# Hybrid two-layer trunk on eight cores: norm chunks spread over the next tile, earlier x loads for the next stage, sums of squares on GpSimd

## The diff under test

- First mixer: of the eight `norm_h` of tile t+2, two stay at the end of tile t, the other six go behind or between the first evictions of tile t+1 (`later_h`); VectorE's `tm` are spread in the same way.
- First handover: x of the feed-forward stage's first tile is loaded quarter by quarter as its places come free (`ff_first`), issued at the start of the last tile; its squares, mean matmul and scaling stand earlier in the programs of the engines.
- Second mixer: the seven additions of squares of each later tile run on GpSimd instead of VectorE; the squares, first spread over the end of one tile and the start of the next, stand in pairs at k = 0, 1, 4, 5 of one tile; the mean matmul moves from k = 4 to 6 (but in tile 0), and the chunks behind it follow later.
- Second handover: other places in memory (two buffers change theirs) let x of the last stage's first tile be loaded from the last tile but one on; its squares, sums and mean matmul stand at k = 2 to 7 of the last tile, ahead of that tile's output projection, and its multiplications alternate with the eight output updates.
- Weights of the feed-forward stages and of the second mixer are loaded into other slots, in an order that follows which slot comes free first.

```diff
@@ -231,7 +231,7 @@
         hid_p2 = view(G0, [128, 10, TT], BF16)
         hid_p3 = view(Q0, [128, 2, TT], BF16)
         xas = [[view(144 * KB, [128, 8, TT], F32), view(160 * KB, [128, 8, TT], F32)],
-               [view(128 * KB, [128, 8, TT], F32), view(160 * KB, [128, 8, TT], F32)]]
+               [view(160 * KB, [128, 8, TT], F32), view(128 * KB, [128, 8, TT], F32)]]
         fh = view(176 * KB, [128, 8, TT], BF16)
         fqa = view(176 * KB, [128, 3, TT], F32)
         fqb = view(182 * KB, [128, TT], BF16)
@@ -242,8 +242,8 @@
         giv = view(199.25 * KB, [128, TT], F32)
         gqa = view(192.25 * KB, [128, 3, TT], F32)
         gqb = view(198.25 * KB, [128, TT], BF16)
-        M1S = [[WC, WH, WB, WV, WO0, WO1, 10, 11], [2, 7, 8, 10, 6, 0, 12, 13]]
-        M2S = [[WF, WG, WQ, 9, 12, 13, 14, 15], [11, 4, 5, 9, 15, 1, 3, 14]]
+        M1S = [[WV, WC, WH, WB, WO0, WO1, 10, 11], [2, 7, 8, 10, 6, 5, 12, 13]]
+        M2S = [[WF, WG, WQ, 9, 12, 13, 14, 15], [11, 4, 0, 9, 15, 1, 3, 14]]
         fw1 = [[slot_view(k, "k") for k in M1S[l]] for l in range(2)]
         fw2 = [[slot_view(k, "w") for k in M2S[l]] for l in range(2)]
...
@@ -269,7 +269,7 @@
         ym = view(112 * KB, [128, 8, TT], BF16)
         gv = view(128 * KB, [128, 8, 512], F32)
         xm = view(144 * KB, [128, 8, TT], F32)
-        t1m = view(168 * KB, [128, 2, TT], F32)
+        t1m = view(124 * KB, [128, 2, TT], F32)
         mhs = [view(176 * KB, [128, 8, TT], BF16), view(9 * SLOT, [128, 8, TT], BF16)]
         st6 = view(184 * KB, [128, 4, 16], F32)
         mv = view(184.25 * KB, [128, 4, 2], F32)
...
@@ -410,6 +411,14 @@
             f_w1(1, v1, 2)
             w.wait_ge(f1_ps, 8 * 32)
             f_w1(1, v1, 3)
+            for t in range(2, NT):
+                for c in range(1, 8):
+                    w.wait_ge(sq_a, 8 * nid(2, t) + c + 1)
+                    w.wait_ge(sum_p, 7 * (t - 2) + c - 1)
+                    if c == 7:
+                        w.wait_ge(n_ps, nid(2, t) if t > 2 else 0)
+                    e.tensor_tensor(out=mqb if c == 7 else mqa[:, 2, :], in0=mqa[:, c % 2, :], in1=mqa[:, 2, :],
+                                    op=ALU.add).then_inc(sum_p, 1)
             w.wait_ge(n_ps, nid(2, 7) + 1)
             f_w2(1, v2, 0)
             w.wait_ge(mv_ps, 64)
@@ -474,7 +483,20 @@
                 w.wait_ge(out_v, 8 * t + c + 1)
                 store(s, ("st", t, c), xs_d[t, :, c, :], xr[:, s, :])
+            def ff_first(q):
+                p = q
+                w.wait_ge(*((X_ps, NV - 4) if q == 2 else (out_ps, 8 * NT - 8) if q == 3 else (q_ps, NV - 4)))
+                if q < 2:
+                    w.wait_ge(b_ps, NV - 4)
+                for c in (2 * q, 2 * q + 1):
+                    w.wait_ge(*x_out.at["st", 0, c])
+                e.dma_start(out=xas[0][0][:, 2 * q:2 * q + 2, :], in_=xs_d[0, :, 2 * q:2 * q + 2, :]).then_inc(
+                    f_in.next(p, ("fx", 0, 0, q)), 16)
+
             for t in range(NT):
+                if t == NT - 1:
+                    for q in range(3):
+                        ff_first(q)
                 if t >= 1:
                     for c in range(4):
                         if 2 <= t + 1 < NT:
@@ -490,6 +512,8 @@
                 if t >= 1:
                     for c in range(4, 8):
                         out_store(t - 1, c)
+                if t == NT - 1:
+                    ff_first(3)
                 for c in range(4):
                     out_load(t, c)
                 if t + 2 < NT:
@@ -518,8 +542,6 @@
                     store(t % 2 * 4 + q, ("fst", l, t, q), (out_d if l else xs_d)[t, :, 2 * q:2 * q + 2, :],
                           xas[l][t % 2][:, 2 * q:2 * q + 2, :])
-            w.wait_ge(out_ps, 56)
-            ff_load(0, 0)
             for c in range(8):
                 out_store(NT - 1, c)
             for c in range(8):
@@ -586,10 +608,10 @@
                         mnorm_load(t + 2, 1, c)
                     for c in range(4, 8):
                         mnorm_load(t + 2, 1, c)
+                if t == NT - 2:
+                    w.wait_ge(rb_v, 8)
+                    ff_load(1, 0)
                 if t == NT - 1:
-                    w.wait_ge(vna_a, 16)
-                    w.wait_ge(vnd_v, 16)
-                    ff_load(1, 0)
                     for c in range(4, 8):
                         mout_load(t, c)
@@ -611,8 +633,6 @@
             for c in range(8):
                 w.wait_ge(*x_out.at["mst", NT - 1, c])
             for t in range(NT):
-                if t == 0:
-                    w.wait_ge(ym_v, 64)
                 if t + 1 < NT:
                     ff_load(1, t + 1)
                 ff_store(1, t)
...
@@ -901,6 +921,8 @@
                 if nt:
                     F(u + 4)
                 Z(u + 1)
+                if last:
+                    norm_sum(1, 0, fqb)
                 if nt:
                     F(u + 5)
                 I(u + 2)
@@ -911,8 +933,6 @@
                     Gt(u + 5)
                 X(u + 2, 0)
                 X(u + 2, 1)
-                if last:
-                    norm_sum(1, 0, fqb)
                 Tr(u + 3)
                 Sc_(u + 3)
                 conv(C, u + 6)
@@ -1031,14 +1051,14 @@
                     mC(t, k)
                     if t + 1 < NT:
                         mV(t + 1, k)
-                    if k == 4 and t + 2 < NT:
+                    if k == (4 if t == 0 else 6) and t + 2 < NT:
                         norm_sum(2, t + 2, mqb)
+                    if k == 7 and t == NT - 1:
+                        norm_sum(3, 0, fqb)
                 if t + 1 < NT:
                     mU(t + 1, 0)
                 for c in range(8):
                     mO(t, c)
-                    if c == 3 and t == NT - 1:
-                        norm_sum(3, 0, fqb)
             for t in range(NT):
...
@@ -1262,14 +1282,22 @@
                 last = t == NT - 1
                 conv = lambda f, v: f(v) if EARLY_CONV <= v < NV else None
+                def later_h(n, lo, hi):
+                    if 2 <= n < NT:
+                        for c in range(lo, hi):
+                            norm_h(0, n, c, hTs[n % 2][:, c, :], tmp[:, c % 2, :])
+
                 def squares(lo, hi):
                     if t + 2 < NT:
                         for c in range(lo, hi):
                             sq_ring(t + 2, c)
+                later_h(t + 1, 2, 4)
                 kd(u)
+                later_h(t + 1, 4, 6)
                 conv(av, u + 3)
                 sb1(u)
+                later_h(t + 1, 6, 8)
                 tanh(u + 2)
                 sb2(u)
                 ln(u + 2)
@@ -1293,6 +1321,9 @@
                 sb1(u + 1)
                 kd(u + 2)
                 e4(u + 3)
+                if last:
+                    for c in range(3):
+                        fsq(0, 0, c)
                 conv(acc_, u + 4)
                 ek(u + 3)
                 sb0(u + 3)
@@ -1303,28 +1334,31 @@
                 osq_(u + 1)
                 squares(1, 4)
                 if last:
-                    for c in range(8):
+                    for c in range(3, 8):
                         fsq(0, 0, c)
                 iln(u + 1)
                 iex(u + 1)
                 if nt:
                     tanh(u + 4)
                 sb1(u + 2)
+                if nt:
+                    tanh(u + 5)
                 conv(acc_, u + 5)
                 sb2(u + 2)
-                if nt:
-                    ln(u + 4)
-                    tanh(u + 5)
-                osq_(u + 2)
                 if last:
                     norm_ln(nid(1, 0), finv)
                     for c in range(4):
                         f_norm_h(0, 0, c)
+                osq_(u + 2)
                 if nt:
                     silu(u + 4)
                     silu(u + 5)
+                if last:
+                    for c in range(4, 8):
+                        f_norm_h(0, 0, c)
                 kd(u + 3)
                 if nt:
+                    ln(u + 4)
                     e4(u + 4)
                 iln(u + 2)
                 if nt:
@@ -1337,9 +1371,6 @@
                 if nt:
                     vt(t + 1, 0)
                 squares(5, 7)
-                if last:
-                    for c in range(4, 8):
-                        f_norm_h(0, 0, c)
                 sb1(u + 3)
                 if nt:
                     vt(t + 1, 1)
@@ -1371,8 +1402,7 @@
                     e0(u + 5)
                 if t + 2 < NT:
                     norm_ln(t + 2, invB)
-                    for c in range(8):
-                        norm_h(0, t + 2, c, hTs[t % 2][:, c, :], tmp[:, c % 2, :])
+                    later_h(t + 2, 0, 2)
             def f_norm_all(t):
...
@@ -1465,32 +1495,30 @@
                         mut(t, k)
                     if t + 1 < NT:
                         mgv(t + 1, k)
-                    if t and k < 4 and t + 2 < NT:
-                        msq(t + 2, 4 + k)
```

(122 more changed lines are left out.)

7 lines of the change are left out of this document (removed).

## The computation

```python
for layer in range(2):
    h = rmsnorm(x, norm_mix_g[layer]) * (1.0 + sc1) + sh1
    if layer == 0:
        p = h @ w_in0                                   # 1024 x 3584
        a_b, a_c, a_h, b_q, b_f, b_i, b_g = split(p)
        y_a = short_conv_mixer(a_b, a_c, a_h, conv_w, conv_b)
        y_b = hgrn2_mixer(b_q, b_f, b_i, b_g, lower_bounds[0], hg_gain)
        y = concat(y_a, y_b) @ w_out0
    else:
        z = gelu(h @ w_in1 + b_in1)                     # 1024 x 2048, halves u and v
        y = spatial_gating_mixer(z, ln_g, ln_b, w_s, b_s) @ w_out1
    x = x + g1 * y
    h = rmsnorm(x, norm_ffn_g[layer]) * (1.0 + sc2) + sh2
    x = x + g2 * (square(relu(h @ w_ff1[layer])) @ w_ff2[layer])
return rmsnorm(x, final_g)
```

## The kernel as it stood

| | |
|---|---|
| time, median of 3 runs | 3046.0 us (lowest 3040.24) |
| profiled execution's own time | 3052.39 us |
| its span on the slowest core | 3050.8 us (cores 3013.8 to 3050.8) |
| TensorE busy with matmuls | 2774.4 us, 91% |
| VectorE / ScalarE / GpSimd busy | 1422.1 / 1267.8 / 80.1 us |
| mean granted TensorE clock | 0.972 |

### Its profile

How to read it: one execution, slowest core, us unless ns; L and a number is a source line. 1 busy time by engine, 2 the same in 40 slices (tenths; PEclk the granted TensorE clock), 3 DMA queues, 4 the chain that set the end, 5 groups by cost and what they waited for, 6 DMA issues and landing times. The chain is left out here.

```text
span 3050.8 us, 37930 instructions; the slowest of 8 cores (3013.8 to 3050.8 us)
## 1 busy us (share of the span) xinstructions
PE 2774.4 (91%) x14229; PEld 1275.4 (42%) x14229; DVE 1422.1 (47%) x2609; ACT 1267.8 (42%) x2020; POOL 80.1 (3%) x99
## 2 busy tenths in 40 slices
PE   3688889895999999999998888886999999999998
PEld 1334444442444444444443434343444444444443
DVE  2567677776232333233232667674243344344343
ACT  4567777775132232232133555543233233233232
POOL 1000000000000000000000000000000000000000
PEclk9899999997999999999999999998999999999999
DMA  9744543429761231231257354448610110110100
GB/s 178 112 115 114 121 108 99 109 77 191 136 122 28 63 76 28 63 79 32 56 113 126 100 163 148 160 145 187 117 56 1 56 56 1 56 56 1 56 28 28
DMA packets 171121, 271.49 MB, mean 89 GB/s; under 512 B 11072, under 2 KB 84544, under 8 KB 170944
## 3 DMA queue, kind: packets, MB, share of 16 engines
q1 hardware_dynamic: 86480, 194.61, 20.0%
q0 software_dynamic: 84464, 74.45, 17.4%
HBM read 276.37 MB, written 67.11 MB: 113 GB/s over the span
## 5 line engine op out<-in xcount | busy, mean ns | idle before, releaser
L627 PE MATMUL ps<-sb_arena 128*128 128x512 bf16 (+3 forms) x13185 | 2724.7, 368 | 150.7 <-ACT sb_arena L1068 62.7
L627 PEld LDWEIGHTS ps<-sb_arena 128*128 128x128 bf16 (+1 forms) x13185 | 1229.5, 99 | 1607.7 <-issue 236.5
L1524 DVE TENSOR_TENSOR sb_arena<-sb_arena 128x512 bf16<-128x512 bf16 (+4 forms) x1266 | 682.3, 554 | 947.0 <-ACT sb_arena L1068 852.5
L1068 ACT ACTIVATE sb_arena<-ps 128x512 bf16<-128x512 f32 (+1 forms) x705 | 412.2, 595 | 1141.1 <-PE ps L627 1086.7
L1068 ACT ACTIVATE sb_arena<-sb_arena 128x512 f32<-128x512 f32 (+5 forms) x721 | 383.5, 561 | 340.8 <-DVE sb_arena L1524 120.8
L1527 DVE SCALAR_TENSOR_TENSOR sb_arena<-ps,sb_modc,sb_arena 128x512 f32<-128x512 f32 x384 | 284.8, 747 | 428.6 <-PE ps L627 420.7
L1069 ACT ACTIVATE sb_arena<-sb_arena,sb_modc,sb_s1c 128x512 bf16<-128x512 f32 x256 | 196.8, 807 | 128.5 <-DVE sb_arena L1524 114.9
L1066 ACT ACT_TABLE_LOAD x112 | 143.7, 1283 | 5.9 <-PE ps L627 2.9
L1524 DVE TENSOR_TENSOR sb_arena<-ps,sb_arena 128x512 f32<-128x512 f32 (+1 forms) x128 | 87.4, 685 | 63.1 <-PE ps L627 62.8
L1527 DVE SCALAR_TENSOR_TENSOR sb_arena<-sb_arena,sb_vcol 128x512 f32<-128x512 f32 x128 | 94.8, 745 | 10.0 <-ACT sb_arena L1069 7.6
L1527 DVE SCALAR_TENSOR_TENSOR sb_arena<-sb_arena,ps 128x128 f32<-128x128 f32 x256 | 88.1, 344 | 23.5 <-PE ps L627 18.9
(11 more groups left out here) (42 smaller groups left out, 219.8 us busy)
## 6 DMA issues: line engine op xcount, KB each, us to landing
sb_arena<-x SPq DMA_DIRECT2D x160, 256.0 KB, 5.8
sb_arena<-xs SPq DMA_DIRECT2D x160, 256.0 KB, 3.6
sb_arena<-xs SPq DMA_DIRECT2D x72, 512.0 KB, 6.4
xs<-sb_arena SPq DMA_DIRECT2D x128, 256.0 KB, 3.4
sb_arena<-w_ff POOLq DMA_DIRECT2D x32, 1024.0 KB, 25.8
sb_arena<-ada_w POOLq DMA_DIRECT2D x48, 512.0 KB, 6.0
xs<-sb_arena SPq DMA_DIRECT2D x32, 512.0 KB, 3.1
out<-sb_arena SPq DMA_DIRECT2D x32, 512.0 KB, 2.7
```

Source lines behind the costliest of these rows:

```text
L627: return e.matmul(out, lhsT, rhs, start=start, stop=stop, skip_group_check=skip)
L1068: return w.on(e.activation(out=out, in_=in_, func=func, scale=scale))
L1524: return w.on(e.tensor_tensor(out=out, in0=in0, in1=in1, op=op))
```

## Forecast, written ahead of the run

TensorE, busy 2774.4 of 3050.8 us, was taken as the bound, so only about 276 us idle could be saved. Terms of 15, 19, 12 and 15 us sum to 61, 3046 - 61 = 2985; predicted 2984 us, between 2955 and 3018.

## On the chip

New time over old: 0.9886, so faster.

The changed kernel takes 3015.05 us (median of 4 executions, lowest 3005.7), the kernel before 3047.76 us beside it; the ratio is 0.9886, with a 95% interval from 0.9844 to 0.9928. That is 1.1%, about 35 us.

What follows compares the result with a forecast made beforehand.

Steps and rivals of the forecast that it cites:

- the first term: First handover: x loaded during the tile before leaves the chain TensorE waits for; 15 us of the 23 saved.
- The early load of x at the first handover: First handover: x's transfer leaves the chain, the exchange of squares and sums stays; 15 us of the 23 saved.
- The second wait there: First handover: TensorE's 4.78 us wait after one of 18.39 us; of the two together 15 us was taken as saved.
- The second handover: Load, squares and sums go ahead of the output projection, which covers the rest; of TensorE's 19.79 us wait, 19 us saved.
- The spread norm of the first mixer: First mixer: six of eight scalings move behind or between later evictions; six tiles at some 2 us give 12 us.
- The 2.93 us wait: First mixer tile: TensorE waits for an eviction behind eight scalings on ScalarE; some 2 us saved in each of six tiles.
- The second mixer: Without the sums of squares in VectorE's order, about 3 us saved in each of five tiles, 15 us.
- Both waits on VectorE: Second mixer tile: 2.81 and 3.02 us, where VectorE has sums of squares in its order; about 3 us a tile saved.
- the way to a slower kernel: Second mixer: GpSimd additions slow VectorE or delay the norm; six tiles lose about 12 us each, time about 3072 us.
- The slower side: Whole kernel: slower, chance 0.04; 72 us lost in the second mixer outweigh the other 46, time about 3072 us.

## Looking back

### Why the prediction was right in direction and range, and its gain nearly twice the measured one

The forecast was 2984 us, 62 us less than before, from four terms that add up to 61. The kernel became 1.1% faster, about 35 us. At 3015.05 us it lies inside the range of 2955 to 3018 us, but close to its upper end, and the larger chance, 0.52, had gone to faster by over 2%, which did not come (0.44 had gone to within 2%). The main cause of the gain is the first term, x loaded earlier at the first handover, which took 17 us off the cores in the mean (14 to 21 us each). Two waits that the change itself brought took back much of the rest, one for x in the output updates of the second handover (12.01 us) and one for a moved logarithm in the first mixer (6.23 us); with the cause of the one or the other taken away alone the kernel took 3000.78 or 3000.53 us (ratios 0.9791 and 0.9807, with intervals that still overlap the changed kernel's, so that the waits and not the times show it). Three of the four terms gave less than forecast, and that the range still held their sum is in part luck.

**The early load of x at the first handover (forecast 15 us): right, 17 us.** The forecast took x's transfer out of the chain that TensorE waits for. The stretch takes 256 us on every core instead of 270 to 277. With the load alone put back at its old place it takes 274 us in the mean, and TensorE's wait of 18 us is there again. This is the largest single part of the gain and the only one that all cores have in full. The second wait there, 4.78 us, stayed as 4.48 us.

**The second handover (forecast 19 us, "nearly all of it"): 14 us on an early core, 5 us on the slowest.** The forecast put load, squares and sums of the last stage's first norm ahead of the last tile's output projection. The step that failed was that this projection covers the rest of the norm. VectorE does its eight norm multiplications in turn with the eight output updates, and the fourth update waits 12.01 us for its x on the slowest core; so the last scaling comes late and TensorE stands for 13.75 us. From the gate matmuls to the first feed-forward matmuls, TensorE's three waits add up on an early core (2) to 20.5 us before (1.73 + 17.03 + 1.70) and 6.1 after (3.06 + 2.33 + 0.72), and on the slowest (3) to 24.1 us before (1.73 + 20.65 + 1.71) and 19.1 after (3.06 + 2.33 + 13.75). The wait ahead of the last stage is 8.0 to 13.8 us on the four late cores and 0.7 to 0.9 us on the four early ones; the late cores had been some 11 us behind before it, for a reason that is not shown. Two runs show both links of the chain: with the multiplications ahead of the updates (3001.61 us) the wait is gone on seven cores of eight; with GpSimd's burst of weight loads held back (3000.78 us) no store there is waited for longer than 4.8 us instead of up to 12.7, and the wait ahead of the last stage is 0.7 us on all eight. The Trainium skill, DMA: Bandwidth & Descriptors, "Issuing engines are not separate DMA queues", says that transfers issued by different engines run on the same 16 DMA engines and interleave there; the traces agree, with a wait of 12.7 us for a 256 KB store issued 2.6 us behind GpSimd's burst of 1 MB loads and at most 4.8 us with the burst held back.

**The spread norm of the first mixer (forecast 12 us): its wait went, and a second move in the diff that I passed over took the gain.** The 2.93 us wait for an eviction behind eight scalings is gone. But the change also moves the logarithm of the next tile's first chunk behind two silu evictions and another eviction. That saves table loads (98 instead of 112), and VectorE's scan waits 6.23 us for the logarithm, TensorE 3.17 us behind VectorE. Five tiles take 7.5 us less in the mean of the eight cores, all of it on cores 4 to 7 (412.0 to 396.1 us), whose tiles ran at a lower granted clock in the one profile of the kernel before; on cores 0 to 3 they took 394.7 us before and 395.5 after. So it is not shown that the change gained anything here. With the logarithm alone put back, the five tiles take 387.7 us, on cores 0 to 3 too: 7 us less than before there, where the forecast had some 10 for five tiles.

**The second mixer (forecast 15 us, 3 us a tile): right in kind, about 1.8 us a tile.** Between the mean matmuls of tiles 3 and 7 a tile went from 53.9 to about 52.1 us. Both waits on VectorE, 2.81 and 3.02 us, are gone or below 1.4 us. In exchange the mean matmul waits 1.32 us for the last addition on GpSimd, and matmuls of the next tile wait 3.87 to 5.30 us for the last scaling, since the whole norm now ends later. I had named this late norm as the way to a slower kernel, at 12 us lost in each tile; it came, but cost less than the change gained. GpSimd's slow additions, 1324 ns each against 684 ns on VectorE, are the smaller part of it: on VectorE, at the same places, they leave tiles of 51.1 us. That the late places of the norm cause the 4 to 5 us is read from the traces; no run moved the norm earlier. Second mixer and second handover together saved 20.6 us in the mean of the cores, of 34 forecast.

The forecast also took TensorE's busy time as fixed. In the two profiles it fell by 8 us in the mean of the cores (2765.6 to 2757.4 us), with a mean granted clock of 0.971 before and 0.977 after. The slower side was not near: TensorE had no more work than before, and the largest new wait, 13.75 us, stood where more than that had gone.

### What to carry to other kernels

Price a removed wait by what ends next at the same place: list the other inputs of the engine that was waiting, and when each arrives on the slowest core, before taking the whole wait as saved. Look for a gain in the mean of the cores on every core, since a few disturbed cores can make it up. Read every moved line of a diff as a change of its own; one logarithm behind two evictions cost as much as the spread norm gave. Where an engine works through two streams in turn, a late operand of one stream holds up the other, so the urgent stream goes first; and in this kernel bulk loads that weren't needed soon were best held until short stores and loads on the critical path had landed.

### What the runs showed of the hardware

Additions on GpSimd lengthen some VectorE operations. Groups of the second mixer from 1700 to 2020 us on core 3 (count, busy us, mean ns, idle before), with the additions on GpSimd:

```profile
L1552 DVE TENSOR_TENSOR sb_arena<-sb_arena 128x512 bf16<-128x512 f32 x52 | 42.6, 818 | 1.7 <-ACT sb_arena L1089 1.7
...
L1552 DVE TENSOR_TENSOR sb_arena<-ps,sb_arena 128x512 f32<-128x512 f32 x51 | 35.2, 691 | 50.5 <-PE ps L647 50.4
```

and with them on VectorE:

```profile
L1544 DVE TENSOR_TENSOR sb_arena<-sb_arena 128x512 bf16<-128x512 f32 x55 | 37.6, 684 | 2.1 <-ACT sb_arena L1081 1.7
...
L1544 DVE TENSOR_TENSOR sb_arena<-ps,sb_arena 128x512 f32<-128x512 f32 x50 | 34.3, 687 | 36.0 <-PE ps L639 36.0
```

The multiplication of two operands in SBUF takes 818 ns in the mean beside GpSimd's additions and 684 ns without them, while the addition that reads one operand from PSUM takes the same. Taken one by one on this core, the 26 multiplications that meet no GpSimd addition took 681 ns in the mean, and the 25 that overlap one took 967 ns, up to 1628. The Trainium skill, SBUF — State Buffer, "SBUF: two separate sides", says that a VectorE operation with two SBUF inputs and a GpSimd operation that reads SBUF exclude each other for a whole instruction; these durations agree in kind. An addition of 128x512 float32 took 1324 ns on GpSimd and 684 ns on VectorE.

With the logarithm put back, TensorE waited 2.23 us at the same place in tile after tile; in one the granted clock behind the wait stayed at 1.00 (2.4 GHz), in another it was 0.52, close to the lower level of 1.2 GHz, and eight matmuls took 3.42 us instead of 1.89.
